# Moving the w_down sums to later blocks and reordering the start of the feed-forward products

**Trace summary.** How to read it: one execution, slowest core, us unless ns; L and a number is a source line. 1 busy time by engine, 2 the same in 40 slices (tenths; PEclk the granted TensorE clock), 3 DMA queues, 4 the chain that set the end, 5 groups by cost and what they waited for, 6 DMA issues and landing times.

```text
span 954.4 us, 11985 instructions
## 1 busy us (share of the span) xinstructions
PE 941.5 (99%) x4393; PEld 780.3 (82%) x4393; DVE 533.4 (56%) x719; ACT 394.0 (41%) x776; POOL 322.3 (34%) x343
## 2 busy tenths in 40 slices
PE   8999999999999999999999999999999999999997
PEld 7888888888888778888888888888888888888885
DVE  4751452276667886545536545455464776545653
ACT  5521432375655643333233333242334454444451
POOL 3410001011111485855855747558462200000022
PEclk9999999999999999999999999999999999999999
DMA  9220333302133417265273462552747896565633
GB/s 310 91 61 23 89 67 94 94 5 85 45 112 111 132 45 220 87 201 175 91 231 128 138 221 93 194 178 88 231 143 256 306 394 223 188 198 198 192 140 133
DMA packets 129631, 143.35 MB, mean 150 GB/s; under 512 B 15832, under 2 KB 92196, under 8 KB 129572
## 3 DMA queue, kind: packets, MB, share of 16 engines
q1 hardware_dynamic: 129044, 142.19, 45.9%
q10 hardware_dynamic: 528, 0.39, 0.2%
HBM read 102.05 MB, written 40.50 MB: 149 GB/s over the span
## 4 chain that ended last, share of the span: by engine, by line
PE 96%; issue 1%; DVE 1%; DMA 1%; POOL 1%; ACT 0%; SPq 0%; DVEq 0%; POOLq 0%; ACTq 0%
PE ps L684 30%; PE ps L686 30%; PE ps L685 30%; PE ps L829 1%; PE ps L807 1%; PE ps L819 1%; PE ps L754 1%; PE ps L880 1%; DMA wv_raw<-in_w_in 1%; PE ps L695 1%; PE ps L836 0%; PE ps L762 0%; DVE x2n L1580 0%; PE ps L772 0%; POOL P_raw L595 0%
## 5 line engine op out<-in xcount | busy, mean ns | idle before, releaser
L1630 DVE TENSOR_TENSOR P_lo<-P_raw,P_hi 128x512 fp32r<-128x512 f32 x132 | 115.2, 887 | 81.4 <-ACT P_hi L1198 81.4
L684 PE MATMUL ps<-T_hi,P_hi 128*128 128x512 f32 x352 | 137.0, 389 | 0.3 <-issue 0.3
L685 PE MATMUL ps<-T_lo,P_hi 128*128 128x512 f32 x352 | 136.9, 389 | 0.0
L686 PE MATMUL ps<-T_hi,P_lo 128*128 128x512 f32 x352 | 136.9, 389 | 0.0
L684 PE MATMUL ps<-rb_hi,ra_hi 128*128 128x512 f32 x308 | 119.8, 389 | 0.0
L685 PE MATMUL ps<-rb_lo,ra_hi 128*128 128x512 f32 x308 | 119.8, 389 | 0.0
L686 PE MATMUL ps<-rb_hi,ra_lo 128*128 128x512 f32 x308 | 119.8, 389 | 0.0
L632 POOL TENSOR_TENSOR wd<-wd 128x256 f32<-128x256 f32 x88 | 79.8, 907 | 97.2 <-DMA wd<-in_w_down 92.0
L1300 ACT ACTIVATE ra_hi<-ra 128x512 fp32r<-128x512 f32 x77 | 48.6, 631 | 98.5 <-DMA rb<-w_down_T 61.1
L549 POOL TENSOR_SCALAR small<-small 128x1 f32<-128x1 f32 (+1 forms) x17 | 8.6, 504 | 220.0 <-ACT ps L1145 125.6
L684 PEld LDWEIGHTS ps<-T_hi,P_hi 128*128 128x128 f32 x352 | 66.1, 188 | 14.5 <-issue 0.7
(11 more groups left out here) (192 smaller groups left out, 1949.1 us busy)
## 6 DMA issues: line engine op xcount, KB each, us to landing
wd<-in_w_down SPq DMA_DIRECT2D x44, 256.0 KB, 3.3
w_down_T<-wd SPq DMA_DIRECT2D x22, 512.0 KB, 4.8
ra<-act_S SPq DMA_DIRECT2D x44, 256.0 KB, 2.7
rb<-w_down_T SPq DMA_DIRECT2D x44, 256.0 KB, 3.0
act_S<-Q SPq DMA_DIRECT2D x33, 256.0 KB, 3.7
ra<-act_A SPq DMA_DIRECT2D x33, 256.0 KB, 5.0
rb<-in_w_down SPq DMA_DIRECT2D x33, 256.0 KB, 5.5
P_raw<-in_w_gate SPq DMA_DIRECT2D x22, 256.0 KB, 3.8
```

Of the source, the lines that this page charges most:

```text
L684: mm(dst, lhs[0], rhs[0], start=start, stop=False, skip_group_check=onto)
L685: mm(dst, lhs[0], rhs[1], start=False, stop=False, skip_group_check=onto)
L686: return mm(dst, lhs[1], rhs[0], start=False, stop=stop, skip_group_check=onto)
L1630: tt(w_l[p, m][:], src[:], w_h[p, m][:].bitcast(F32), ALU.subtract).then_inc(w_split, 1)
```

**Old kernel.**

| what | value |
|---|---|
| median time | 956.52 us |
| profiled execution's own time | 956.22 us |
| its span | 954.4 us |
| TensorE busy | 941.5 us (99%) |
| VectorE busy | 533.4 us (56%) |
| ScalarE busy | 394.0 us (41%) |
| GpSimd busy | 322.3 us (34%) |
| mean granted TensorE clock | 0.997 |

**Reference program.**

```python
x = x + jnp.concatenate([y_a, y_b], axis=-1) @ w_out[l]
h = rms_norm(x, ffn_norm_g[l])
x = x + (jax.nn.silu(h @ w_gate[l]) * (h @ w_up[l])) @ w_down[l]
return rms_norm(x, final_norm_g)
```

**Change tried.** The pieces of w_down are dealt out otherwise: none in block 0, three in blocks 1 and 2, two in each later block, the first two of a block ahead of the sums S1 to S4 of the next block. SyncE's loads and stores follow. GpSimd's sums S3 of block 0 no longer wait for the last x2n. On VectorE, T3 of row blocks 6 and 7 is formed together with T2 and ahead of T4, instead of later in two separate calls; the T low half of row block 6 is formed before the norm of row block 7, and the low half of weight P2 right after that norm. ScalarE's high half of T1 waits for all of the combinations.

```diff
--- before.py
+++ after.py
@@ -203,7 +203,7 @@
     PREP += [[(p, m) for p in ("P1", "P2", "P6", "P4", "P5", "P7", "P3") for m in range(2)]] * (IT - 1)
     SUMS = [[(n, m) for n in order for m in range(2)] for order in [("S1", "S2", "S4", "S3")] + [("S1", "S2", "S3", "S4")] * (IT - 1)]
 
-    WD_AT = [[0]] + [[2 * i - 1, 2 * i] for i in range(1, IT - 1)] + [[2 * IT - 3, 2 * IT - 2, 2 * IT - 1]]
+    WD_AT = [[], [0, 1, 2], [3, 4, 5]] + [[2 * i, 2 * i + 1] for i in range(3, IT)]
 
     OUT = [(0, 0), (0, 1)] + [u for r in range(T - 1) for u in ((r + 1, 0), (r + 1, 1), (r, 2), (r, 3))] + [(T - 1, 2), (T - 1, 3)]
 
@@ -477,11 +477,10 @@
                     for m in range(2):
                         weights(i + 1, "A11", m)
                 if i:
-                    wd_store(WD_AT[i - 1][-1])
+                    wd_load(WD_AT[i][0])
                 if not last:
                     for m in range(2):
                         weights(i + 1, "A21", m)
-                wd_load(WD_AT[i][0])
                 if i:
                     for n in ("A12", "S1", "S2", "S3", "S4"):
                         a_store(i - 1, n)
@@ -490,10 +489,14 @@
                         weights(i + 1, "A12", m)
                     for m in range(2):
                         weights(i + 1, "A22", m)
-                a_store(i, "A11")
                 if i:
                     wd_store(WD_AT[i][0])
                     wd_load(WD_AT[i][1])
+                a_store(i, "A11")
+                if i:
+                    wd_store(WD_AT[i][1])
+                if i in (1, 2):
+                    wd_load(WD_AT[i][2])
                 if last:
                     sp.wait_ge(A11_out[0], 16 * (IT // 2 + 1))
                     sp.wait_ge(A11_out[1], 16 * (IT // 2))
@@ -504,9 +507,9 @@
                     step_load(4)
                     sp.wait_ge(prod_done, done_at(i, "P5", 1))
                     step_load(5)
-                    wd_store(WD_AT[i][1])
-                    wd_load(WD_AT[i][2])
                 a_store(i, "A22")
+                if i in (1, 2):
+                    wd_store(WD_AT[i][2])
             sp.wait_ge(prod_done, done_at(IT - 1, "P7", 1))
             for n in (6, 7, 8):
                 step_load(n)
@@ -515,7 +518,6 @@
                 a_store(IT - 1, n)
             for n in (9, 10):
                 step_load(n)
-            wd_store(WD_AT[-1][2])
             sp.wait_ge(A12_S_out, 80 * IT)
             step_load(11)
             sp.wait_ge(x2_stored[2], 32)
@@ -651,17 +653,15 @@
 
             pool.wait_ge(x2_sq, T)
             root(ssq2[:, T - 1:T], ms2[:, T - 1:T], rstd2[:, T - 1:T], D, ms2_ready, rstd2_ready, T)
-            w_sum(0, *SUMS[0][5])
-            pool.wait_ge(x2n_ready, T)
-            for n, m in SUMS[0][6:]:
+            for n, m in SUMS[0][5:]:
                 w_sum(0, n, m)
             for i in range(IT):
-                if i:
-                    wd_sums(WD_AT[i][0])
+                for q in WD_AT[i][:2]:
+                    wd_sums(q)
                 if i + 1 < IT:
                     for n, m in SUMS[i + 1]:
                         w_sum(i + 1, n, m)
-                for q in WD_AT[i][1 if i else 0:]:
+                for q in WD_AT[i][2:]:
                     wd_sums(q)
                 a_sums(i)
             for r in range(HT):
@@ -1176,7 +1176,7 @@
 
             def combo_to_hi(n):
                 act_e.wait_ge(out_done, 4 * T)
-                act_e.wait_ge(h2_ready, 2 * T - 2 if n == "T1" else 2 * T)
+                act_e.wait_ge(h2_ready, 2 * T)
                 actv(COMBO_HI[n].rearrange("p t k n -> p t (k n)"), COMBO_RAW[n].rearrange("p t k n -> p t (k n)"), ACT.Copy).then_inc(combo_hi, 1)
 
             def weight_hi(i, p, m):
@@ -1587,22 +1587,17 @@
                     tt(lo, ps[:, 7, :], hi.bitcast(F32), ALU.subtract).then_inc(h2_ready, 1)
                     return
                 t = r - HT
-                T1, T4, T2 = (x.rearrange(flat) for x in (T14_raw[:, t, 0], T14_raw[:, t, 1], T23_raw[:, t, 0]))
+                T1, T4, T2, T3 = (x.rearrange(flat) for x in (T14_raw[:, t, 0], T14_raw[:, t, 1], T23_raw[:, t, 0], T23_raw[:, t, 1]))
                 dve.wait_ge(combo_raw, 2 * r + kh + 1)
                 if kh == 0:
                     tt(T1, ps[:, H2_BANK[r, kh], :], T1, ALU.subtract).then_inc(h2_ready, 1)
                 else:
-                    dve.wait_ge(h2_ready, 2 * r + (r < T - 1))
-                    tt(T2, ps[:, H2_BANK[r, kh], :], T1, ALU.subtract).then_inc(T2_raw, 1)
-                    if r < T - 2:
-                        h2_T3(r)
+                    src = ps[:, H2_BANK[r, kh], :]
+                    dve.wait_ge(h2_ready, 2 * r + 1)
+                    tt(T2, src, T1, ALU.subtract).then_inc(T2_raw, 1)
+                    tt(T3, src, T3, ALU.subtract).then_inc(h2_ready, 1)
                     dve.wait_ge(T2_raw, t + 1)
                     tt(T4, T4, T2, ALU.subtract).then_inc(T4_raw, 1)
-
-            def h2_T3(r):
-                T3 = T23_raw[:, r - HT, 1].rearrange("p k n -> p (k n)")
-                dve.wait_ge(combo_raw, 2 * r + 2)
-                tt(T3, ps[:, H2_BANK[r, 1], :], T3, ALU.subtract).then_inc(h2_ready, 1)
 
             def T2_to_lo(t):
                 flat = "p k n -> p (k n)"
@@ -1671,10 +1666,10 @@
                 add_out(r, 3)
             weight_lo(0, "P2", 0)
             weight_lo(0, "P6", 0)
+            h2_lo(T - 2, 0)
             norm_x2(T - 1)
-            h2_lo(T - 2, 0)
+            weight_lo(0, "P2", 1)
             h2_lo(T - 2, 1)
-            weight_lo(0, "P2", 1)
 
             def sum_product(i, n):
                 g, m = n // 2, n % 2
@@ -1714,8 +1709,6 @@
                     T2_to_lo(2)
                     T2_to_lo(3)
                     weight_lo(i, "P6", 1)
-                    h2_T3(T - 2)
-                    h2_T3(T - 1)
                     weight_lo(i, "P5", 0)
                     combo_to_lo("T1")
                     weight_lo(i, "P5", 1)
```

**Effect.** New time over old: 1.0074, so slower.

The changed kernel took 962.61 us in its first four runs (median; 961.77 to 964.91) against 956.55 us, 6.1 us slower. In longer series the changed kernel has a median of 963.37 us (31 runs, these four and the profiled one included, 961.20 to 967.32), and the kernel before one of 956.34 us (25 runs, 956.08 to 956.80). The ratio on record, 1.0074 with a 95% interval of 1.0056 to 1.0090, fits these, 7.0 us slower. The profiled execution of the changed kernel took 963.60 us, with a span of 961.8 us at a granted clock of 0.997, the clock of the kernel before.

What follows compares the result with a forecast made beforehand. The prediction took TensorE, busy for 99% of the span, as the bound. P3 starting 0.6 us earlier or 0.4 us later, with the w_down sums at zero, made about -0.2 us: 956.3 us, range 954.7 to 957.9 us.

Steps and rivals of the forecast that it cites:

- The new place of the w_down sums: GpSimd, later blocks: no TensorE wait there before, each sum several microseconds before its product, so counted as zero.
- eight GpSimd operations out of block 0: GpSimd, block 0: reordering the w_down sums takes eight operations out and packs them into later blocks.
- The norm x2n: VectorE, block 0: starts about 1.1 us later, ends 0.2 us later if first, 1.3 us if one S3 sum goes first.
- The wait ahead of P3: TensorE, block 0: the 1.5 us wait takes up P6's 0.6 to 1.7 us delay; P3 starts -0.6 or +0.4 us.
- The strongest way to slower: Start of block 0: x2n loses its turn, B22's low half meets another GpSimd sum (1.3 us), P6 late; 958.6 us.
- a lost turn at x2n: VectorE, block 0: one S3 sum (1.27 us) goes before x2n, which then ends 1.3 us later.
- one more GpSimd sum beside B22's low half: VectorE ahead of P3: B22's low half meets one more GpSimd sum, another 1.3 us, in the slower case.

**Why the prediction was wrong.**

The main cause: the new deal puts two w_down pieces through one buffer ahead of the S sums of the next block, and the second piece's data and its sums come too late. With only that deal put into the kernel before, it took 963.70 us against 956.34 us; with the old deal put back and the rest of the change kept, 956.24 us. With the second piece's reload left out, and its four sums still ahead of S1, it took 956.35 us.

- **The new place of the w_down sums was counted as zero.** "No wait of TensorE lies there before, and each sum there still has several microseconds before its product, so I count it as zero." This step failed: the new deal alone cost 7.4 us. The slack was there: in the kernel before, the low half of P1 of block 3 was ready at 425.6 us and TensorE took it up at 433.6 us, 8.0 us later. What was not worked out is the delay that it had to hold. The first piece must be stored (issued at 414.20 us) before the second can be loaded (420.31 us); its sums ran from 424.28 us, and S1 started 10.9 us later than before (427.87 against 416.95 us). The kernel before had the same round trip (store at 413.82, load at 419.61 us), but ran that piece's sums behind S1 to S4, from 429.72 us. The prediction also counted eight GpSimd operations out of block 0; the diff takes one piece out, four. What counts is that each later block has two pieces ahead of S1, eight sums, where it had one.
- **The slack is what decides.** With S1 6.3 us late, in the kernel that took only one of the second piece's four sums, nothing was lost (956.38 us); with S1 10.9 us late, TensorE waited. The three waits together show 4.7 us, and 7.2 us were lost between P3 of block 0 and the first down product.
- **A part of each wait is VectorE's.** With S1 so late, the low half of P1 is formed at once behind the first S3 sum and beside the second: 1.66 us at block 3, against 0.68 us in the kernel before. TensorE goes on 0.06 us after its end, so about 1 us of the 1.8 us lost there is this slowness, an estimate from these rows. It costs only where the slack is gone: in the kernel with one of the second piece's sums, the same low half took 1.69 us, and TensorE took it up 1.9 us after its end.
- **The norm x2n was to end 0.2 us later if it went first, 1.3 us later if one S3 sum did.** The second happened, and a little more: it ended 1.5 us later (322.69 against 321.16 us), and TensorE's wait for it grew from 0.6 to 1.8 us. Both began in the same moment. The first S3 sum took its usual 1.28 us, x2n 2.36 us, where it takes 1.28 us with GpSimd idle, and the S3 pair 3.50 us, against 2.54 us before. The Trainium skill, SBUF — State Buffer, "Who interferes with whom", says that a VectorE instruction with two SBUF inputs contends with a GpSimd instruction that reads SBUF, and that the order of issue decides which of the two is blocked. The trace fits this: x2n is longer by 1.08 us and the pair by 0.96 us.
- **The wait ahead of P3 was to take up that delay, with P3 starting 0.6 us earlier to 0.4 us later.** Right: P6 started 1.7 us later (330.1 against 328.4 us), the worse end of the 0.6 to 1.7 us foretold, but the wait of 1.5 us ahead of P3 is gone, P3 of block 0 started 0.2 us later (346.6 against 346.4 us), and the reordered start alone gave a ratio of 0.9998 (0.9989 to 1.0008).
- **"The strongest way to slower" was looked for in the wrong place**: a lost turn at x2n, which came and cost nothing measurable, and one more GpSimd sum beside B22's low half, which did not come. B22's low half took 3.38 us in both kernels.

Why TensorE waits in some blocks only can be read from the changed kernel's trace. From a block's first P1 matmul to S1 of the next block it took 29.6, 32.2, 32.8, 29.2, 29.0, 29.6, 28.8, 31.3 and 28.5 us in blocks 1 to 9 (in block 2 of the kernel before, 21.4 us). The waits shown follow blocks 2, 3 and 8, the three above 31 us; up to 29.6 us none is shown. Blocks 2 and 3 come after the two blocks with three pieces, whose third store still holds the buffer: their first load was issued 9.6 and 10.0 us after their first P1 matmul, against 6.1 us in blocks 1 and 8. In block 8 the store took 6.9 us, and the second of the first load's two transfers 5.6 us; no other block had both so long. What made them slow there stays open.

**What to carry to other kernels.**

Work moved into an engine's idle time brings its inputs with it: follow the buffer, and the store that must land before its next load, before calling the move free. Compare the lateness that results with the slack of what stands behind it in the same engine's list, both in microseconds; here a slack of 8 us hid a delay of 6.3 us and not one of 10.9 us. With one buffer, two pieces in a row cost a store, a load and the sums; with other work between them the round trip is hidden.

**What the runs showed of the hardware.**

The store of 512 KB held the buffer for 6.1 us between its issue and that of the next load when SyncE had issued eleven transfers in the 8 us ahead of it; the median of these stores in the changed kernel, from issue to landing, is 3.5 us. That the eleven transfers are the reason is not shown. The issue itself took 1.40 us; what the next load waits for is the landing.

A VectorE operation and a GpSimd operation lengthened each other where they ran side by side: x2n took 2.36 us beside an S3 pair and 1.28 us with GpSimd idle, the pair 3.50 us instead of 2.54 us.

Small waits of TensorE are not all shown as idle time: since matmul records of 0.39 us start 0.23 us apart, a start late by up to 0.16 us counts as busy. The waits added up to 4.7 us where the starts show 6.8 us.

The kernel that waits on this chain also scatters: its 31 runs spread over 6.1 us, against 0.7 us for 25 runs of the kernel before. Why its runs differ is not shown.
